# The order of VectorE's low parts and of the next tile's sums in the up-projection of a two-layer block

### Which function is being tuned?

```python
def _swiglu(h, wg, wu, wd):
    return (jax.nn.silu(h @ wg) * (h @ wu)) @ wd

x = x + 0.5 * mod[:, :, 2] * _swiglu(pre(x, 0), P['ffn_wg'][l, 0], P['ffn_wu'][l, 0], P['ffn_wd'][l, 0])
...
x = x + 0.5 * mod[:, :, 8] * _swiglu(pre(x, 2), P['ffn_wg'][l, 1], P['ffn_wu'][l, 1], P['ffn_wd'][l, 1])
```

### What does the change do?

In S tiles VectorE now does `low(0)` ahead of the next tile's sum4, and `low(1)` ahead of its low4. In the first two tiles of a feed-forward ScalarE casts the third tile's two halves earlier: the first (SUM_1) in tile 0, ahead of the copy `t_head(l, f, 1)`, and the second (SUM_4) in tile 1, ahead of `t_head(l, f, 2)`. Ahead of the last feed-forward TensorE does 8 small matmuls on the identity instead of 3.

```diff
-BUSY = {0: 17, 2: 8, 5: 3}
+BUSY = {0: 17, 2: 8, 5: 8}
...
                         t_head(l, f, 0)
                         high(0)
                         high(1)
+                        cast(l, stage, 2, SUM_1)
                         t_head(l, f, 1)
                     elif start and slot == 1:
                         silu(0)
                         silu(1)
+                        cast(l, stage, 2, SUM_4)
                         t_head(l, f, 2)
-                        cast(l, stage, 2, SUM_1)
                         high(0)
-                        cast(l, stage, 2, SUM_4)
                         high(1)
...
                         prod(0)
+                        low(0)
                         lead("sum4")
-                        low(0)
                         wait_main(dve, main_unit(l, stage, 4 * slot + 3))
                         v.tensor_tensor(up_bank(1), up_bank(1), u2[:], ALU.add).then_inc(combined, 1)
                         prod(1)
+                        low(1)
                         lead("low4")
-                        low(1)
```

### Where does the old version spend its time?

The page is one execution under the profiler, slowest core; times in us unless marked ns, Lnnn a source line. Parts: engine busy times, 40 slices in busy tenths (PEclk is TensorE's granted clock), DMA queues, the critical chain, the costliest instruction groups (busy, mean ns, idle before and its releaser), DMA issues. The chain is left out here.

```text
span 2514.8 us, 59172 instructions
## 1 busy us (share of the span) xinstructions
PE 2465.9 (98%) x23812; PEld 2338.1 (93%) x23812; DVE 1640.3 (65%) x3406; ACT 1046.4 (42%) x1986; POOL 1008.7 (40%) x768
## 2 busy tenths in 40 slices
PE   6999999999999999999999999999999999999999
PEld 4999998999988999999999999989998899899999
DVE  5677683377884466858666858635778824859493
ACT  3434343333465343434443434443344643435252
POOL 3443445333313444444444444443342235344443
PEclk9999999999999999999999999999999999999999
DMA  7353526322213424423532433552232135122232
GB/s 273 122 181 119 174 101 217 145 69 93 98 60 109 167 96 135 163 98 109 188 116 89 179 118 135 185 216 69 69 104 69 60 118 185 68 94 100 94 108 93
DMA packets 112645, 313.56 MB, mean 125 GB/s; under 512 B 19132, under 2 KB 45802, under 8 KB 95226
## 3 DMA queue, kind: packets, MB, share of 16 engines
q1 hardware_dynamic: 103424, 290.60, 33.5%
q10 hardware_dynamic: 8970, 19.44, 2.1%
HBM read 299.56 MB, written 10.66 MB: 123 GB/s over the span
## 5 line engine op out<-in xcount | busy, mean ns | idle before, releaser
L1090 POOL TENSOR_TENSOR w_lo<-raw,w_hi 128x512 fp32r<-128x512 f32 (+1 forms) x440 | 551.1, 1278 | 904.3 <-ACT w_hi L1221 875.8
L1097 POOL TENSOR_TENSOR w_lo<-raw,w_hi 128x512 fp32r<-128x512 f32 x228 | 331.0, 1466 | 447.0 <-ACT w_hi L1258 447.0
L2706 PE MATMUL bank<-h_hi,w_hi 128*128 128x260 f32 (+1 forms) x1312 | 380.7, 290 | 4.1 <-POOL w_lo L1109 3.5
L1221 ACT CAST w_hi<-raw 128x1024 fp32r<-128x1024 f32 (+2 forms) x164 | 216.5, 1320 | 384.9 <-PE bank L2708 271.6
L2707 PE MATMUL bank<-h_hi,w_lo 128*128 128x260 f32 (+1 forms) x1312 | 369.6, 282 | 0.0
L2708 PE MATMUL bank<-h_lo,w_hi 128*128 128x260 f32 (+1 forms) x1312 | 369.3, 281 | 0.0
L2853 PE MATMUL bank<-t_hi,w_hi 128*128 128x260 f32 x1216 | 345.7, 284 | 7.5 <-DVE u L2156 4.5
L2707 PE MATMUL bank<-mid_hi,w_lo 128*128 128x260 f32 x1232 | 348.6, 283 | 0.0
L2706 PE MATMUL bank<-mid_hi,w_hi 128*128 128x260 f32 x1232 | 348.6, 283 | 0.0
L2708 PE MATMUL bank<-mid_lo,w_hi 128*128 128x260 f32 x1232 | 347.3, 282 | 0.0
L2855 PE MATMUL bank<-t_hi,w_lo 128*128 128x260 f32 x1216 | 343.9, 283 | 0.0
(11 more groups left out here) (398 smaller groups left out, 6241.9 us busy)
## 6 DMA issues: line engine op xcount, KB each, us to landing
raw<-in_w SPq DMA_DIRECT2D x120, 1024.0 KB, 4.9
raw<-in_w SPq DMA_DIRECT2D x128, 512.0 KB, 4.1
ada_ring<-in_ada SPq DMA_DIRECT2D x68, 256.0 KB, 5.5
ada_ring<-in_ada SPq DMA_DIRECT2D x48, 320.0 KB, 5.3
raw<-in_w SPq DMA_DIRECT2D x32, 384.0 KB, 3.2
ada_ring<-in_ada SPq DMA_DIRECT2D x48, 192.0 KB, 5.2
ada_low<-in_ada SPq DMA_DIRECT2D x20, 256.0 KB, 4.8
out_y<-x ACTq DMA_DIRECT2D x4, 1040.0 KB, 13.9
```

Source lines behind the costliest of these rows:

```text
L1090: last = pool.tensor_tensor(w_lo[j][:, cols], raw[j][:, cols], w_hi[j][:, cols].bitcast(F32), ALU.subtract)
L1097: pool.tensor_tensor(place(w_lo, l, stage, slot, piece), src, place(w_hi, l, stage, slot, piece).bitcast(F32), ALU.subtract).then_inc(sema ...
L1221: s.copy(w_hi[j][:, 0:n], raw[j][:, 0:n]).then_inc(head_split[j], 1)
L2706: mm(out, wh(wb), xh(xb), start=(n == 0), stop=False)
```

### How long did it take before?

| | |
|---|---|
| median of 3 runs | 2517.33 us (2516.96 to 2518.22) |
| the profiled execution | 2517.25 us |
| its span in the trace | 2514.8 us |
| TensorE matmul busy | 2465.9 us, 98% |
| VectorE busy | 1640.3 us, 65% |
| ScalarE busy | 1046.4 us, 42% |
| GpSimd busy | 1008.7 us, 40% |
| granted TensorE clock, mean | 0.999 |

### What did the forecast say?

It took TensorE to set the pace, with VectorE almost as full. A net 0.44 us in each of 64 tiles gave 28 us, less 4 us of gains: +24 us, so 2541 us, 8 times in 10 between 2515 and 2566 us.

### Did it help?

Run time went up by 0.66%.

The changed kernel takes 2535.7 us (median of 3 runs, 2535.39 to 2537.2) against 2517.33 us before: ratio 1.0066, 95% interval 1.0052 to 1.008, so it is slower by 18.4 us. The profiled execution's span is 2533.6 us, 18.8 us longer, at the same granted clock of 0.999.

The account below looks back on a forecast made before the run.

Parts of the forecast that it names:

- the uncovered waits: Seven-product tiles: VectorE waits 0.49 us for ScalarE's copy before each mid_lo, twice per tile, 0.98 us.
- What comes back: Fourth sum, 1.56 us against 0.68 us for a same-size low part: waits let its neighbour go ahead, returning 0.3 us per tile.
- What VectorE had in hand: Seven-product tile: VectorE's one recorded wait, for TensorE, leaves it 0.24 us before it sets the pace.
- The way to a faster kernel: Later fourth sum falls to 0.68 us, returning 0.88 us per tile; about 2513 us; faster by over 0.2% had chance 0.11.
- the excess of 0.74 us: Per seven-product tile: 0.98 us of new waits against 0.24 us in hand, at most 47 us over 64 tiles.
- The gains of 4 us: At most 0.9 us of TensorE's waits for mid_lo and 3.5 us for GpSimd's direct low parts saved.

### Why was the prediction right, and which of its terms were off?

**The main cause.** The low part of the second half of a tile's result now stands directly behind the product it is taken from, and there VectorE waits 0.51 us for ScalarE's copy, which the next tile's last low part covered before. VectorE had about 0.24 us in hand in such a tile, so it comes to set the pace there, and TensorE comes to wait for it: in the changed kernel its weight loads ahead of the products on token sums stood idle 29.3 us in all, 15.6 us more than before. With this one instruction moved and nothing else, the kernel took 2541.94 us against 2518.89 us, ratio 1.0092. With the low part of the first half moved alone it took 2519.9 us, ratio 1.0002. With both moved and the rest as before, 2530.2 us, ratio 1.005, which is most of the measured loss (1.0066). So the first move costs nothing by itself, and beside the second it even gives some 12 us back.

**That the uncovered waits would make VectorE set the pace: right.** The forecast was 2541 us, from two waits of 0.49 us in each of 64 tiles against 0.24 us in hand. There were 128 new waits of 0.52 us each, 66.3 us in all. The most frequent length of a tile went from 10.05 to 10.28 us. Over the 64 intervals between neighbouring seven-product tiles of a stage, the kernel lost 14.3 of the 18.8 us by which the trace is longer; where the other 4.5 us come from is not shown.

**What comes back: right in kind, too small in size.** The forecast allowed 0.3 us per tile, since the fourth weight sum looked as if something slowed it. It gave back 45.3 us, 0.71 us per tile; the third sum took back 13.3 us, 0.21 us per tile, which the forecast had not seen. Net, 0.50 us per tile on average, and in an ordinary tile, by the durations of one before and one after, 0.88 - 0.33 = 0.55 us. The traces point to GpSimd as the neighbour (no run takes its low parts away). In a tile of the kernel before, its two low parts ran back to back (the trace lists them as one row):

```profile
2423.73 2.99 POOL L1097 TENSOR_TENSOR w_lo<-raw,w_hi 128x512 fp32r<-128x512 f32 x2 [2.14 <-ACT w_hi L1258]
```

and the fourth sum began at 2424.00 us and took 1.56 us, until 0.58 us after the second of them had begun:

```profile
2424.98 1.74 POOL L1097 TENSOR_TENSOR w_lo<-raw,w_hi 128x512 fp32r<-128x512 f32 x1
```

So it waited out GpSimd's first low part, ran, and held up the second (1.74 instead of some 1.3 us). After the change the sum begins 1.16 us after that low part has begun instead of 0.27, when it is nearly done, and waits hardly at all. The first wait is therefore free: VectorE waits for ScalarE instead of for GpSimd. The third sum goes the other way. GpSimd's low part beside it, before and after:

```profile
2420.27 1.32 POOL L1097 TENSOR_TENSOR w_lo<-raw,w_hi 128x512 fp32r<-128x512 f32 x1 [3.56 <-ACT w_hi L1258]
```

```profile
2428.49 1.32 POOL L1097 TENSOR_TENSOR w_lo<-raw,w_hi 128x512 fp32r<-128x512 f32 x1 [5.53 <-ACT w_hi L1258]
```

Before, the third sum began 0.75 us behind the start of that low part (at 2421.02 us); after, 0.43 us behind (at 2428.92 us). Both times it ended 0.55 or 0.56 us after it, so it takes 1.45 instead of 1.12 us. The Trainium skill has this in SBUF — State Buffer, section SBUF: two separate sides: a VectorE operation with two inputs in SBUF and a GpSimd operation that reads SBUF share a port pair, and whichever starts first has it for the whole instruction. This case's traces agree: the fourth sum took 1.56 us beside GpSimd's low parts, and 0.69 us in the eight tiles before the change in which no GpSimd operation ran beside it.

**What VectorE had in hand: right in an ordinary tile.** The forecast took 0.24 us per tile from one row. The waits for TensorE's fourth product shrank by 10.6 us in 42 waits fewer, 0.25 us each. With the measured terms an ordinary tile's excess is 1.03 - 0.55 - 0.24 = 0.24 us; 36 of the 64 intervals grew by about that much, 0.25 us on average. The forecast had 0.44 us.

**The way to a faster kernel: its condition came true, and the kernel was slower.** The forecast named as its strongest rival that the later fourth sum falls to 0.68 us and gives back 0.88 us per tile, more than the excess of 0.74 us. In 54 of 76 tiles it did fall, to 0.68 us (eight others had taken 0.69 us before already). What the rival left out is the third sum, which took 0.33 us of it back, and the other length of the fourth.

**Not foreseen: the fourth sum's two lengths.** It is over 1.7 us in 10 of 76 tiles (before, in one). Eight of the ten intervals with a long one grew by 1.3 to 1.5 us, 11.3 us together; 36 others grew by about 0.25 us, 9.2 us; 17 gave back 6.2 us, where the end of a stage, or other matmuls of TensorE between the tiles, let VectorE catch up. The long ones alone are not the cause. With only the first half's low part moved there are nine, but VectorE, with no second wait to bear, makes up for them, and the 64 intervals add up to 0.6 us more than before.

**The gains of 4 us: wrong.** The forecast booked TensorE's 3.5 us of waits for GpSimd at the starts of the feed-forwards, and 0.9 us for mid_lo, as saved. The first did vanish. But with the casts drawn forward GpSimd's low parts run beside VectorE's token sums at the start: the third one's twelve instructions took 14.3 instead of 5.0 us, the fourth one's 5.1 instead of 11.2 us. VectorE comes later to its first tiles, and TensorE's waits for mid_lo went from 0.9 to 6.4 us with the casts and warming matmuls alone, which ran at 1.0005 (0.9995 to 1.0014) of the time before. That run excludes this part alone as the cause of the loss: by its interval it costs at most 3.5 us.

The steps that were off are sizes. In an ordinary tile 0.55 instead of 0.30 us came back, which made the forecast too slow: 64 tiles at 0.24 instead of 0.44 us are 15 instead of 28 us, an estimate. The tiles with a long fourth sum, which it did not have, and the gain of 4 us that was none made it too fast. These errors cancelled in part, so that 2541 us lies within 5 us of 2535.7 us is in part luck.

### What carries over to other kernels?

On engines that work through a fixed order, an instruction between a producer and the reader of its copy on another engine is cover: before moving it, look at what the reader waits for where nothing stands between (here 0.49 us, read from tiles that already had that order) and at how much that engine has in hand per tile. Moves of one kind need not cost alike: the first of these cost nothing, since it only exchanged a wait for a neighbour's port, and the second cost 23 us by itself. Moving another engine's work earlier can have a price too: the earlier casts set GpSimd's low parts beside VectorE's token sums, and while 3.5 us of TensorE's waits went, 5.5 us of others came. Where VectorE and GpSimd both read SBUF, look at which of their operations overlap before giving a duration a fixed price.

### What did the runs show of the hardware?

How long the fourth sum takes hangs on a few hundredths of a microsecond. After the change 54 of the 76 began 0.01 to 0.09 us ahead of GpSimd's second low part, and took 0.68 us; ten began 0.03 to 0.08 us behind its start, and took 1.75 to 1.81 us. In one tile after the change GpSimd's two low parts were

```profile
2431.95 1.29 POOL L1097 TENSOR_TENSOR w_lo<-raw,w_hi 128x512 fp32r<-128x512 f32 x1 [2.13 <-ACT w_hi L1258]
```

```profile
2433.20 1.75 POOL L1097 TENSOR_TENSOR w_lo<-raw,w_hi 128x512 fp32r<-128x512 f32 x1
```

and the sum began at 2433.11 us, just before the first ended: it took 0.68 us, and GpSimd's second was held up (1.75 us). In the tile before, the second low part began at 2421.66 us and the sum 0.04 us later:

```profile
2421.66 1.30 POOL L1097 TENSOR_TENSOR w_lo<-raw,w_hi 128x512 fp32r<-128x512 f32 x1
```

```profile
2421.23 0.43 DVE L2113 TENSOR_TENSOR mid_lo<-bank,mid_hi 128x260 fp32r<-128x260 f32 x1 [0.52 <-ACT mid_hi L1371]
2421.70 1.81 DVE L2023 TENSOR_TENSOR raw<-raw,sum 128x512 f32<-128x512 f32 x1
```

Now GpSimd kept its 1.30 us and the sum ended at 2423.51 us, 0.55 us after GpSimd (2422.96 us). The interval with it was 11.54 us (2418.75 to 2430.29 in the starts of line 2163):

```profile
2418.75 0.42 DVE L2163 TENSOR_TENSOR bank<-bank,u 128x260 f32<-128x260 f32 x1
...
2430.29 0.42 DVE L2163 TENSOR_TENSOR bank<-bank,u 128x260 f32<-128x260 f32 x1
```

The mid_lo in front of the long sum, which takes one of its inputs from a bank and not from SBUF, ran beside GpSimd in its usual 0.43 us.
